# Hybrid layers: pairs of heads side by side on TensorE, softmax weights applied in the gate, decays spread by DMA

## What was changed

- The two heads of a pair are worked together: their scores use row halves 0-63 and 64-127 in turn and go to banks 2 to 5, their products with the values use the two column halves in turn and go to bank 6.
- The probabilities stay unnormalised through the transposes and the product with v. The reciprocal sums are spread over the partitions by a TensorE product into a bank of the dense rota, and multiplied into the gate.
- The cumulated decay rates are written to DRAM once a layer by a GpSimd DMA, and read back for each chunk and group as a broadcast to 128 partitions (`A`, 512 KB). ScalarE forms the capped difference with eight Relu instructions and then the exponentials. The one-hot products and VectorE's subtraction and cap are gone.
- Chunk 0 has no product with the earlier state, and chunk 3 makes no new state. The copies of b and x for a chunk are gone.
- The second attention tile and the second group's output of a chunk are finished after the next chunk's first dense tile.

```diff
+    for L in range(2):
+        e.wait_ge(*s["decay"](L))
+        e.dma_start(m.ins["decays"][L], m.acF[0:16, :]).then_inc(*s["rates"].add(L))
+        e.wait_ge(*s["rates"](L))
+        for c in range(NT):
+            for g in range(2):
+                if c or g:
+                    e.wait_ge(*s["exped"]("decays", L, c if g else c - 1, 1 - g))
+                e.dma_start(m.A[:, :, :], m.ins["decays"][L, 8 * g:8 * g + 8, c * P:(c + 1) * P].partition_broadcast(P)).then_inc(
+                    *s["rates_spread"].add(L, c, g))
...
-        def win_logits(c, t, hh):
-            half = slice(64 * hh, 64 * hh + 64)
+        def win_logits(c, t):
             e.wait_ge(*s["copied"]("qw", L, c, t))
             for q in (1, 2, 3, 0):
...
+                for hh in range(2):
+                    half = slice(64 * hh, 64 * hh + 64)
+                    b, c0, n = 2 + 2 * hh + WIN_AT[q] // T, WIN_AT[q] % T, 256 if q else P
+                    if c0 == 0:
+                        free(b)
+                    w = mm(psum[b][:, c0:c0 + n], m.qW[half, t, q * P:(q + 1) * P],
+                           m.kW[half, t, (q + 1) * P - n:(q + 1) * P], c0 == 0, True)
+                    if q in (2, 0):
+                        w.then_inc(*s["scores"].add("win", L, c, t, hh, b))
+            for hh in range(2):
+                for b in (2 + 2 * hh, 3 + 2 * hh):
+                    emptied[b] = s["masked"]("win", L, c, t, hh, b)
...
+        def win_spread(c, t):
+            b = m.bank["win", L, c, t] = next_bank()
+            e.wait_ge(*s["step"]("winweight", L, c, t))
+            free(b)
             for q in range(NT):
...
+                for hh in range(2):
+                    z = 12 * (2 * t + hh) + 4 + q
+                    w = mm(psum[b][64 * hh:64 * hh + 64, q * P:(q + 1) * P], m.ST[:, z:z + 1].to_broadcast([P, 64]),
+                           m.IDENT, q == 0, True)
+            w.then_inc(*s["spread"].add("win", L, c, t))
+            emptied[b] = s["evened"]("win", L, c, t)
+        def win_values(c, t):
+            e.wait_ge(*s["copied"]("pwt", L, c, t, 0, 3))
+            e.wait_ge(*s["copied"]("pwt", L, c, t, 1, 5))
+            free(6)
+            for q in range(NT):
+                for back in range(2 if q else 1):
+                    for hh in range(2):
+                        at = (q - 1) * 256 + P if back else q * 256
+                        w = mm(psum[6][64 * hh:64 * hh + 64, q * P:(q + 1) * P],
+                               m.vW[:, q - back, t * P + 64 * hh:t * P + 64 * hh + 64], m.PWT[hh][:, at:at + P],
+                               q == 0, back == 1 or q == 0)
+            w.then_inc(*s["values"].add("win", L, c, t))
+            emptied[6] = s["gated"]("win", L, c, t)
...
+            emptied[b] = s["copied"]("bt", L, c)
+        def chunk_x(c, g):
+            b = m.bank["x", L, c, g] = next_bank()
+            free(b)
+            for j in range(4):
+                w = turn(psum[b][:, j * P:(j + 1) * P], m.XS[:, g * 4 + j, c * P:(c + 1) * P])
+            w.then_inc(*s["chunk"].add("x", L, c, g))
+            emptied[b] = s["chunked"]("xdt", L, c, g)
...
         def chunk_state(c, g):
+            if c == NT - 1:
+                return
             e.wait_ge(*s["chunked"]("xdd", L, c, g))
             e.wait_ge(*s["copied"]("bt", L, c))
-            free(5)
-            mm(psum[5][:, :], m.bT[:, g, :], m.XDD[:, :], True, True).then_inc(*s["chunk"].add("state", L, c, g))
-            emptied[5] = s["chunked"]("pv", L, c, g)
+            free(7)
+            mm(psum[7][:, :], m.bT[:, c % 2, g, :], m.XDD[:, :], True, True).then_inc(*s["chunk"].add("state", L, c, g))
+            emptied[7] = s["chunked"]("pv", L, c, g)
         def chunk_out(c, g):
             e.wait_ge(*s["chunked"]("mx", L, c, g))
-            if c or g:
-                e.wait_ge(*s["chunked"]("pv", L, c if g else c - 1, 1 - g))
             free(7)
             for h in range(8):
                 hd = g * 8 + h
                 o = psum[7][64 * (h % 2):64 * (h % 2) + 64, (h // 2) * P:(h // 2 + 1) * P]
-                mm(o, m.PV[:, hd * 64:(hd + 1) * 64], m.CEX[:, h, :], h < 2, False)
-                w = mm(o, m.XDT[:, hd * 64:(hd + 1) * 64], m.MX[:, h, :], False, True)
+                if c:
+                    mm(o, m.PV[:, hd * 64:(hd + 1) * 64], m.CEX[:, h, :], h < 2, False)
+                w = mm(o, m.XDT[:, hd * 64:(hd + 1) * 64], m.MX[:, h, :], h < 2 and c == 0, True)
             w.then_inc(*s["chunk"].add("y", L, c, g))
             emptied[7] = s["chunked"]("y", L, c, g)
...
+        def pair_end(c):
+            win_spread(c, 1)
+            win_values(c, 1)
+            chunk_out(c, 1)
         for c in range(NT):
             win_query(c, 0)
+            if c:
+                pair_end(c - 1)
+            else:
+                e.wait_ge(*s["step"]("conv", L, 11))
             chunk_begin(c)
-            win_logits(c, 0, 0)
+            chunk_x(c, 0)
+            win_logits(c, 0)
+            chunk_x(c, 1)
             win_query(c, 1)
-            win_logits(c, 0, 1)
-            chunk_decays(c, 0)
+            if c:
+                chunk_state(c - 1, 1)
             zb = next_bank()
             gate_half(c, 0, 0, zb)
-            win_turn(c, 0, 0)
-            chunk_state(c, 0)
+            win_turn(c, 0)
             gate_half(c, 0, 1, zb)
-            win_values(c, 0, 0)
-            win_turn(c, 0, 1)
-            win_logits(c, 1, 0)
+            win_logits(c, 1)
+            win_values(c, 0)
             chunk_out(c, 0)
-            win_values(c, 0, 1)
-            win_logits(c, 1, 1)
-            chunk_decays(c, 1)
             zb = next_bank()
             gate_half(c, 1, 0, zb)
-            win_turn(c, 1, 0)
-            chunk_state(c, 1)
+            win_spread(c, 0)
+            place["tile"] += 1
+            chunk_state(c, 0)
             gate_half(c, 1, 1, zb)
-            win_values(c, 1, 0)
-            win_turn(c, 1, 1)
-            chunk_out(c, 1)
-            win_values(c, 1, 1)
+            win_turn(c, 1)
         for j in range(KD):
             dense(A_hi, A_lo, KD, ("zs", L, j), "gated")
+            if j == 0:
+                pair_end(NT - 1)
...
         def chunk_exponents(c, g):
...
+            at = c * 16 + g * 8
+            if c or g:
+                e.wait_ge(*s["chunk"]("y", L, c if g else c - 1, 1 - g))
+            e.wait_ge(*s["rates_spread"](L, c, g))
+            for h in range(8):
+                i = e.activation(m.MX[:, h, :], m.A[:, h, :], ACT.Relu, scale=-1.0, bias=m.TM[:, 1, at + h:at + h + 1])
+            i.then_inc(*s["relu"].add("decays", L, c, g))
+            if c:
+                e.activation(m.CEX[:, :, :], m.A[:, :, :], ACT.Exp)
+            e.wait_ge(*s["relu"]("decays", L, c, g))
+            e.activation(m.MX[:, :, :], m.MX[:, :, :], ACT.Exp, scale=-1.0).then_inc(*s["exped"].add("decays", L, c, g))
...
+        e.wait_ge(*s["step"]("conv", L, 11))
         for c in range(NT):
-            chunk_copies(c)
             win_query(c, 0)
             b_turned(c)
+            chunk_exponents(c, 0)
             win_exponents(c, 0, 0)
+            win_exponents(c, 0, 1)
             win_query(c, 1)
-            win_exponents(c, 0, 1)
-            chunk_exponents(c, 0)
-            win_probs_out(c, 0, 0)
+            win_probs_out(c, 0)
             win_gate(c, 0)
-            win_probs_out(c, 0, 1)
             win_exponents(c, 1, 0)
             win_exponents(c, 1, 1)
             chunk_exponents(c, 1)
-            win_probs_out(c, 1, 0)
             win_gate(c, 1)
-            win_probs_out(c, 1, 1)
+            win_probs_out(c, 1)
...
+        def win_weights(c, t):
+            pair = ST[:, 24 * t:24 * t + 24].rearrange("p (h a) -> p h a", h=2)
+            den = pair[:, :, 4:8]
+            e.wait_ge(*s["exped"]("win", L, c, t, 1))
+            e.tensor_tensor(den, den, pair[:, :, 8:12], ALU.add).then_inc(*step("windens", L, c, t))
+            after("windens", L, c, t)
+            e.reciprocal(den, den).then_inc(*step("winweight", L, c, t))
         def chunk_decays(c, g):
             at = c * 16 + g * 8
...
+            e.wait_ge(*s["exped"]("decays", L, c, g))
+            e.wait_ge(*s["chunked"]("cbt", L, c))
+            i = e.tensor_tensor(m.MX[:, :, :], m.MX[:, :, :], m.CBT[:, g:g + 1, :].to_broadcast([P, 8, P]), ALU.mult)
+            if c:
+                i = e.tensor_tensor(m.CEX[:, :, :], m.CEX[:, :, :],
+                                    m.cF[:, g:g + 1, c * P:(c + 1) * P].to_broadcast([P, 8, P]), ALU.mult)
+            i.then_inc(*s["chunked"].add("mx", L, c, g))
+            if c < NT - 1:
+                e.wait_ge(*s["chunked"]("xdt", L, c, g))
+                if c or g:
+                    e.wait_ge(*s["chunk"]("state", L, c if g else c - 1, 1 - g))
+                e.tensor_tensor(by_head(m.XDD[:, :]), by_head(m.XDT[:, g * T:(g + 1) * T]),
```

(159 more changed lines are left out.)

67 lines of the change are left out of this document (14 added, 53 removed).

## The program it belongs to

```python
# sliding-window attention, blocks of 128 queries, band of 256 keys
scores = einsum("bnqkgd,bnskd->bnkgqs", q, kb) * (HEAD_DIM ** -0.5) - slopes * dist   # outside the window: -inf
m = maximum(scores.max(-1), sink)
p = exp(scores - m)
probs = p / (p.sum(-1) + exp(sink - m))
attn = einsum("bnkgqs,bnskd->bnqkgd", probs, vb) * silu(z_attn)
# state-space scan, chunks of 128
a_cs = cumsum(dt * a);  xdt = x * dt
cb = einsum("bclgn,bcsgn->bcgls", cc, bc)
y_diag = einsum("bcgls,bcghls,bcsghp->bclghp", cb, exp_segsum(a_cs), xdt)   # exp(a_cs[l] - a_cs[s]), l >= s
states = einsum("bclgn,bcghl,bclghp->bcghpn", bc, exp(a_cs[-1] - a_cs), xdt)
# carried: state = state * exp(a_cs[-1]) + states, started from zero
y_off = einsum("bclgn,bcghpn,bcghl->bclghp", cc, prev_state, exp(a_cs))
y = y_diag + y_off + x * d_skip
```

## Where the time went without the edit

| | |
|---|---|
| time, median of three runs | 1903.56 us (1899.82 to 1906.57) |
| the profiled execution | 1906.72 us, span 1905.2 us |
| PE busy | 1764.3 us (93%) |
| PE weight load busy | 1425.6 us (75%) |
| DVE (VectorE) busy | 1164.9 us (61%) |
| ACT (ScalarE) busy | 686.8 us (36%) |
| chain of waits that ended last | PE 77%, DVE 17%, ACT 4%, issue 2%, DMA 1% |
| L284 in that chain | 13% of the span |
| the last copies of turned probabilities | ScalarE, 1049.3 to 1727.1 us |

### Profiler output for the unedited kernel

How to read it: one execution, slowest core, us unless ns; L and a number is a source line. 1 busy time by engine, 2 the same in 40 slices (tenths; PEclk the granted TensorE clock), 3 DMA queues, 4 the chain that set the end, 5 groups by cost and what they waited for, 6 DMA issues and landing times.

```text
span 1905.2 us, 21436 instructions
## 1 busy us (share of the span) xinstructions
PE 1764.3 (93%) x8472; PEld 1425.6 (75%) x8472; DVE 1164.9 (61%) x1992; ACT 686.8 (36%) x1234; POOL 0.3 (0%) x5
## 2 busy tenths in 40 slices
PE   7898889999889999999899999999979899999995
PEld 6576558788678888888677877887857688788784
DVE  4689673457576555422775677756367677765634
ACT  4322332254442222222343444433234244443411
POOL 0000000000000000000000000000000000000000
PEclk9889999999989999999998999999979999999997
DMA  5312112233212232333221111122213111111211
GB/s 194 111 45 89 34 45 88 100 100 100 67 66 88 90 100 99 111 108 102 67 93 62 34 34 45 36 76 92 96 36 109 56 45 37 42 45 56 85 60 44
DMA packets 41460, 142.22 MB, mean 75 GB/s; under 512 B 4624, under 2 KB 6800, under 8 KB 41232
## 3 DMA queue, kind: packets, MB, share of 16 engines
q1 hardware_dynamic: 36288, 132.14, 20.9%
q10 hardware_dynamic: 5072, 8.71, 1.3%
HBM read 137.16 MB, written 3.67 MB: 74 GB/s over the span
## 4 chain that ended last, share of the span: by engine, by line
PE 77%; DVE 17%; ACT 4%; issue 2%; DMA 1%; ACTq 0%; DVEq 0%
PE bank L240 21%; PE bank L245 20%; PE bank L243 20%; PE bank L284 13%; DVE WL L1166 3%; PE bank L288 2%; DVE SC L1301 2%; DVE T L1299 1%; DVE XS L1180 1%; ACT WH L750 1%; DVE ACV L1180 1%; DVE PW L1180 1%; DVE SUMS L1198 0%; DMA CON<-con_dram 0%; DVE ST L1679 0%
## 5 line engine op out<-in xcount | busy, mean ns | idle before, releaser
L240 PE MATMUL bank<-AH,WH 128*128 128x512 f32 (+1 forms) x1368 | 563.9, 412 | 39.8 <-ACT AH L757 14.1
L243 PE MATMUL bank<-AH,WL 128*128 128x512 f32 (+1 forms) x1368 | 547.8, 400 | 0.0
L245 PE MATMUL bank<-AL,WH 128*128 128x512 f32 (+1 forms) x1368 | 523.6, 400 | 0.0
L1166 DVE TENSOR_TENSOR WL<-RAW,WH 128x1024 fp32r<-128x1024 f32 x252 | 307.0, 1221 | 159.4 <-ACT WH L750 159.4
L240 PEld LDWEIGHTS bank<-AH,WH 128*128 128x128 f32 (+1 forms) x1368 | 264.2, 193 | 110.5 <-ACT AH L757 16.2
L750 ACT ACTIVATE WH<-RAW 128x1024 fp32r<-128x1024 f32 x252 | 264.0, 1051 | 187.8 <-PE bank L240 187.6
L243 PEld LDWEIGHTS bank<-AH,WL 128*128 128x128 f32 (+1 forms) x1368 | 264.8, 194 | 59.8 <-issue 4.3
L245 PEld LDWEIGHTS bank<-AL,WH 128*128 128x128 f32 (+1 forms) x1368 | 263.8, 193 | 59.9
L240 PE MATMUL bank<-OH,WH 128*128 128x512 f32 x256 | 102.5, 400 | 8.3 <-DVE TCV L1180 3.8
L243 PE MATMUL bank<-OH,WL 128*128 128x512 f32 x256 | 100.8, 394 | 0.0
L1068 ACT ACTIVATE PW<-PW,ST 128x256 f32<-128x256 f32 (+1 forms) x128 | 60.2, 471 | 112.0 <-DVE ST L1682 112.0
(11 more groups left out here) (266 smaller groups left out, 2322.0 us busy)
## 6 DMA issues: line engine op xcount, KB each, us to landing
RAW<-ws_dram SPq DMA_DIRECT2D x252, 512.0 KB, 3.3
X<-x_dram ACTq DMA_DIRECT2D x8, 256.0 KB, 10.0
out_dram<-X ACTq DMA_DIRECT2D x8, 256.0 KB, 2.0
bias_rows<-ROW ACTq DMA_DIRECT2D x8, 192.0 KB, 1.9
STRIP<-bias_rows ACTq DMA_DIRECT2D x1, 1024.0 KB, 5.4
memX<-mem_dram ACTq DMA_DIRECT2D x1, 1024.0 KB, 4.9
CON<-con_dram ACTq DMA_DIRECT2D x1, 680.0 KB, 9.0
LPARS<-lpar_dram ACTq DMA_DIRECT2D x1, 110.0 KB, 11.5
```

The lines of the kernel that those rows point to most:

```text
L240: w = e.matmul(o, wh, hi(k), start=k == 0, stop=False, skip_group_check=True)
L243: w = e.matmul(o, wl, hi(k), start=False, stop=False, skip_group_check=True)
L245: w = e.matmul(o, wh, lo(k), start=False, stop=k == nk - 1, skip_group_check=True)
L1166: e.tensor_tensor(m.WL[:, j, :], m.RAW[:, j, :], m.WH[:, j, :].bitcast(F32), ALU.subtract).then_inc(*s["unit_split"].add(u))
```

## A guess before measuring

The prediction took TensorE to set the pace in the two hybrid layers' chunks. Its work falling by 72 us, plus 5 us net of waits, 77 us in all, gave 1827 us, range 1805 to 1865.

## On the chip

The kernel now needs 5.6% less time.

The kernel after takes 1795.88 us (median of four runs, 1792.5 to 1797.72) against 1901.69 us before in the same comparison; the ratio is 0.9438, interval 0.9413 to 0.9463. The profiled execution is 1792.5 us, its span 1791.0 us. The profiled execution before (1906.7 us) was at the slow end of its runs and this one at the fast end, so the two traces lie 114 us apart, 8 more than the medians.

A forecast was written before the change was run, and what follows sets the result against it.

The forecast's parts named there:

- pairing the products with the values: Second product with the probabilities, column halves side by side: about 1.8 us a pair instead of 3.5, 27 us over 16 pairs.
- pairing the scores: Scores, 1.78 us a head: if the two row halves overlap likewise, 16 pairs give 28 us; no row showed it.
- the one-hot products: 128 one-hot instructions a layer on TensorE, estimated at 0.11 us each: 28 us saved in both layers.
- chunks without a state: Products with a zero state and the last chunk's states, dropped from TensorE: about 5 us saved.
- spreading the weights: Added TensorE work spreading the softmax weights: 16 instructions for each of 16 pairs at 0.06 us, 16 us.
- The failed step: TensorE's waits in both layers: some 25 us idle, 5 us won net, as the row shortens and ScalarE gains Relus.
- The sum of the work: TensorE time taken out of both hybrid layers, less the added spreading: 72 us.
- The slower way: GpSimd transfers over 20 us each; ScalarE, then TensorE, waits some 10 us at 16 half-chunks: about 1985 us; slower: 0.04.

## Review

### Why the prediction was wrong: direction and work right, the waits far too small

**Main cause of the measured outcome.** Two things together made the 106 us, from 1901.7 to 1795.9. TensorE's small products shrank by 38 us in the chunks of each layer, 76 us in both. And the chain over VectorE and ScalarE that held up TensorE in the old half-chunks (one attention tile and one group, eight a layer) no longer ends last, so that this work really comes off, and 34 us of waits and half-clock stretches go with it: 16 us in layer 0, 18 in layer 1. By the two traces this sum is 3 us larger than the medians' difference.

**TensorE's work.** The prediction summed 72 us: 27 from pairing the products with the values, 28 from pairing the scores, 28 from the one-hot products, 5 from chunks without a state, less 16 for spreading the weights. The two traces show, as twice layer 0: 28, 27, 31, 5 and 16, in all about 76. The overlap of row halves, which no row had shown, is there: 16 score instructions in 1.79 us, where 8 took 1.78. With the loops exchanged, so that a pair's heads follow each other, the kernel after took 1826.9 us, 32 more. With 16 one-hot products put back in each half-chunk as pure extra work it took 1831.3 us, 34 more: 31 of their own length, and some of the low clock that this kernel showed behind the chunks.

**The failed step: waits, sized at 5 us net.** The prediction read 2.46 us idle in a stretch of 40, made 25 us of it for both layers, and kept all but 5 of these as waits that would stay or come back. It measured about 34 won. This was wrong in two ways.

1. The stretch of 40 us stood for all, and in it the granted clock was 1.00. Over the chunks of both layers TensorE was idle 11 us, not 25. What the stretch did not hold was half clock: elsewhere in the chunks the same tile of twelve products took 4.44 us and not 2.86, at 1.2 GHz in part, and counts as busy. These stretches took 18.8 us from both layers' chunks before and none after. They are no cost on top of the waits, they mostly filled them: a chunk with two such stretches took 54.1 us and one with none 53.7.
2. It expected the chain over the other engines to hold up a shorter run of TensorE work nearly as often as before. But VectorE's normalisation had gone from the way of the probabilities, the decays no longer pass through PSUM bank 5 (which the state product needs), and each head of a pair has its own banks. The kernel after has no TensorE wait in the chunks of either layer, and 40.00 busy us in 40.

**The sum of the work was right only because the parts came together, which was luck.** Work was priced as if TensorE's own work set the length of every half-chunk. It did not. With the one-hot products of the kernel before cut to a third of their time (10.5 us less in layer 0) it took 1907.4 us against 1903.9: nothing gained. TensorE's wait for the normalised probabilities rose from nothing to 10.2 us in that layer, that for bank 5 from 3.7 to 7.5. The state product stood 6.7 us behind the end of the second head's scores, as it did with all the one-hot products in place. Without the normalising multiplications the kernel before took 1899.6 us; without both 1894.1 us, held by bank 5 for 12.7 us in layer 0. From the other end: with the multiplications put back in the kernel after, and the spreads taken out, it took 1830.3 us, 34 more, with 17.3 us of waits for them in layer 0. So in the old half-chunk the chain from the second head's scores over mask, maxima, normalisation, subtraction and reading of bank 5 to the state product was as long as TensorE's work beside it.

**The slower way** that was feared, transfers over 20 us each: they landed in 5.7 us.

**What stays open.** Which of the moved order, the four banks and the decays outside PSUM closes the last wait was not separated; no kernel with the old order and the new operations was run. Nor is it settled what brings the half-clock stretches. They are in the chunks of the kernel before and of the three made from it, and in the one with the normalisation back; they are in neither the kernel after, nor with the one-hot products added, nor with a pair's heads in turn. The traces show two kinds. In the kernel before, and in it without the normalising multiplications, all 22 falls in the chunks began during, or up to 1.4 us behind, the same 3.6 us of small products: one head's scores on 64 rows, then sixteen one-hot products on 16 rows, TensorE busy throughout (32 such stretches in the two kernels). Where that stretch is not in the program as it was (one-hot products cut to two, or the normalisation put back in the kernel after), all 17 falls began during, or up to 2 us behind, TensorE waits of 0.9 to 3.6 us. So neither waits nor one-hot products alone fit: with the normalising multiplications out of the kernel before, TensorE waited 1.8 us in layer 0 and the stretches took 11.9, and one-hot products behind the scores of a pair, on both row halves, brought none. One-hot products behind a single head's scores, in the new schedule, were not run.

### What to carry to other kernels

Before pricing work taken from the busiest engine, lay its work between two hand-overs beside the chain on the other engines between the same two. Where both are about as long, shortening one alone gives next to nothing; the time falls when both are shortened and no third chain ends just behind them. An engine at 93% busy can still be held by one at 61%, if each half-chunk has a chain without a gap. Read the granted clock in stretches as short as one tile before adding up idle time: a half-clock stretch is counted as busy and can hide a wait of about the same length.

### What the runs showed of the hardware that was not expected

- The granted clock fell from 1.00 to 0.50 while TensorE was busy 2.00 of 2 us just before, with one head's scores and sixteen 16-row products, and came back within some 4 us; the tile of twelve products in which it fell took 1.6 us longer. The Trainium skill, "TensorE: Matmul & The Clock Gate", Part 1, ties the low clock to an engine that has been idle. This trace does not agree: at 1041 to 1047 us TensorE was busy throughout. Where the falls followed waits of TensorE (0.9 to 3.6 us, as with the normalisation put back in the kernel after), the trace is nearer to it.
- Heads that follow each other on different row halves overlap in part: 16 instructions in 2.7 us, against 1.7 in turns, and 3.4 for two stretches of eight apart.
